# Expert dot products in two halves of 512 columns, in an adaLN decoder step with PEER retrieval

**Trace summary.** One profiled execution on the slowest core, in us unless ns is written; L12 is line 12 of the kernel. 1 busy time (PEld: TensorE's weight loads), 2 busy tenths in 40 slices (PEclk: granted clock), 3 DMA queues, 4 the chain that ended last, 5 costly groups with the idle time before them and its releaser, 6 DMA issues.

```text
span 2175.6 us, 25747 instructions
## 1 busy us (share of the span) xinstructions
PE 1560.5 (72%) x9280; PEld 764.9 (35%) x9280; DVE 1321.9 (61%) x3189; ACT 353.1 (16%) x934; POOL 1190.8 (55%) x1097
## 2 busy tenths in 40 slices
PE   5873768776578699878584899888877751564665
PEld 2453234431234346524341456535423310111111
DVE  1369876787867455486666656487875336534342
ACT  0211121111122111112131211121312110010011
POOL 0023666475776645466636545477665356654755
PEclk8887879887788797988777897987978785766778
DMA  9868989998999999999959799999997998999998
GB/s 358 314 237 335 374 313 352 387 400 345 351 350 359 351 379 371 358 409 335 359 189 343 247 372 389 384 343 340 357 339 287 345 317 334 396 419 367 376 338 300
DMA packets 213941, 751.57 MB, mean 345 GB/s; under 512 B 27236, under 2 KB 35628, under 8 KB 213816
## 3 DMA queue, kind: packets, MB, share of 16 engines
q0 software_dynamic: 155136, 564.20, 69.0%
q1 hardware_dynamic: 58680, 185.72, 22.1%
HBM read 747.74 MB, written 2.10 MB: 345 GB/s over the span
## 4 chain that ended last, share of the span: by engine, by line
PE 42%; DVE 14%; DMA 14%; issue 13%; POOL 7%; another core or an unknown queue 7%; ACT 2%; SPq 1%; DVEq 0%; ACTq 0%; POOLq 0%
PE yacc L1275 13%; DMA vring<-in_peer_v,expert 6%; POOL uring L814 4%; DVE uring L2047 3%; POOL vring L814 3%; PE pp L1126 3%; PE pp L1037 3%; PE pq L1126 2%; PE pp L1063 2%; PE ps L871 2%; PE ps L1161 2%; DMA uring<-in_peer_u,expert 2%; PE ps L934 1%; DMA wring<-in_sg_w_in 1%
## 5 line engine op out<-in xcount | busy, mean ns | idle before, releaser
L814 POOL DMA_INDIRECT uring<-in_peer_u,expert x512 | 580.8, 1134 | 479.3 <-DVE dots L2047 195.9
L1275 PE MATMUL yacc<-vring,diag 64*64 64x512 f32 x4096 | 653.9, 720 | 212.0 <-DMA vring<-in_peer_v,expert 88.9
L814 POOL DMA_INDIRECT vring<-in_peer_v,expert x512 | 537.4, 1050 | 451.7 <-PE yacc L1275 276.6
L2047 DVE CUSTOM_DVE_ANT_0 uring<-uring,h 128x1024 f32<-128x1024 f32 x512 | 614.6, 1226 | 196.1 <-DMA uring<-in_peer_u,expert 170.8
L1275 PEld LDWEIGHTS yacc<-vring,diag 64*64 64x64 f32 x4096 | 157.3, 152 | 564.0 <-issue 372.9
L1567 ACT ACTIVATE diag<-cst,wts 128x64 f32<-128x64 f32 (+1 forms) x528 | 155.2, 338 | 489.2 <-PE yacc L1275 240.3
L1063 PE MATMUL pp<-hT,wring 128*128 128x128 f32 x1024 | 130.2, 290 | 8.0 <-DMA wring<-in_peer_w_q 4.7
L1063 PEld LDWEIGHTS pp<-hT,wring 128*128 128x128 f32 x1024 | 125.9, 205 | 25.2 <-issue 23.3
L1930 DVE TENSOR_REDUCE arena<-arena 128x16 f32<-128x1024 f32 x64 | 77.9, 1216 | 81.9 <-ACT arena L1506 72.1
L1126 PE MATMUL pp<-w_uk,arena 128*128 128x512 f32 x128 | 77.9, 699 | 12.4 <-issue 12.4
L1318 ACT ACTIVATE arena<-ps 128x512 f32<-128x512 f32 (+6 forms) x77 | 39.8, 532 | 272.7 <-remote 99.4
(11 more groups left out here) (306 smaller groups left out, 1868.9 us busy)
## 6 DMA issues: line engine op xcount, KB each, us to landing
wring<-in_peer_w_q SPq DMA_DIRECT2D x48, 1024.0 KB
wring<-in_sg_w_in SPq DMA_DIRECT2D x48, 768.0 KB
wring<-in_w_mod SPq DMA_DIRECT2D x35, 1024.0 KB
wring<-in_sg_w_out SPq DMA_DIRECT2D x18, 1024.0 KB
uring<-in_w_mod SPq DMA_DIRECT2D x9, 1024.0 KB, 12.1
wring<-in_mla_w_o SPq DMA_DIRECT2D x9, 1024.0 KB
uring<-in_peer_u,expert POOLq DMA_INDIRECT x512
vring<-in_peer_v,expert POOLq DMA_INDIRECT x512
```

The lines of the kernel that those rows point to most:

```text
L814: pool.indirect_dma_start(ring[:, slot % RING, :], None, table[n // 3], bass.IndirectOffsetOnAxis(ap=idx, axis=0)).then_inc(land[slot % RI ...
L1275: last = pe.matmul(yacc[64 * q:64 * q + 64, r], diag[at, slot % RING, :], v[at, 512 * q:512 * q + 512], start=first, stop=final)
L2047: dve.tensor_tensor_reduce(u, u, rows_h[:, :], 1.0, 0.0, ALU.mult, ALU.add, dots[:, p % 2, i:i + 1]).then_inc(u_used, 1)
```

**Old kernel.**

| what | before |
|---|---|
| median of 3 runs (lowest to highest) | 2158.46 us (2154.9 to 2168.82) |
| profiled execution, its own time | 2177.43 us |
| its span | 2175.6 us |
| TensorE (matmul) busy | 1560.5 us, 72% |
| VectorE busy | 1321.9 us, 61% |
| GpSimd busy | 1190.8 us, 55% |
| ScalarE busy | 353.1 us, 16% |
| DMA | 751.57 MB, mean 345 GB/s; gathers and other software queues 69.0% of 16 engines, hardware queues 22.1% |

**Computes.**

```python
idx = e1 * N_KEYS + e2
g = jax.nn.softmax(top, axis=-1).astype(xt.dtype)
act = jax.nn.gelu(jnp.einsum('thkd,td->thk', u_tab[idx], xt))
return jnp.einsum('thk,thkd->td', g * act, v_tab[idx])
```

**Patch.** Each dot becomes two instructions, over columns 0 to 511 and 512 to 1023, each with a partial sum of its own in `dots`, which gets one more dimension. The buffer is given back after the second. At the start of the GELU of each step one addition over the step's 16 (or 8) columns joins the partial sums. The tables are the same.

```diff
-        dots, wts = sb("dots", [P, 2, TOPK]), sb("wts", [P, 2, TOPK])
+        dots, wts = sb("dots", [P, 2, 2, TOPK]), sb("wts", [P, 2, TOPK])
...
                 u = uring[:, g % RING, :]
-                dve.tensor_tensor_reduce(u, u, rows_h[:, :], 1.0, 0.0, ALU.mult, ALU.add,
-                                         dots[:, p % 2, i:i + 1]).then_inc(u_used, 1)
+                for half in range(2):
+                    at = slice(D // 2 * half, D // 2 * (half + 1))
+                    last = dve.tensor_tensor_reduce(u[:, at], u[:, at], rows_h[:, at], 1.0, 0.0, ALU.mult, ALU.add,
+                                                    dots[:, p % 2, half, i:i + 1])
+                last.then_inc(u_used, 1)
...
                 dve.wait_ge(u_used, SLOT0[p + 1])
-                d = dots[:, p % 2, 0:m]
+                d = dots[:, p % 2, 0, 0:m]
+                chain(tt(d, d, dots[:, p % 2, 1, 0:m], ALU.add))
```

**After the run.** Slower: a run takes 2.0% more time than it did.

The changed kernel took 2209.04 us in the median of 10 runs (2193.97 to 2213.98), the kernel before 2158.57 us in 10 runs (2153.83 to 2179.44). The ratio is 1.0203, with a 95% interval of 1.0167 to 1.0239: 2.0% slower, 44 us by the ratio. The prediction was 2168 us, at most 2190.

The account below looks back on a forecast made before the run. The gathers, not VectorE, were taken to bound the kernel. A tenth of 56 us (6 us) plus a third of up to 15 us for later freed buffers made about 10 us more: 2168 us, range 2153 to 2190.

Parts of the forecast that it names:

- the price on VectorE: Split dots: 1.24 us each, 0.09 us more, about 48 us over 528 slots; added sums about 8 us.
- the length of the instructions: Half dots on VectorE: priced by added time only, with no term for their being shorter; columns read and bytes gathered unchanged.
- a tenth: Dots on the chain that ended last: about 65 of their 634 us, so 6 of VectorE's added 56 us reach the end.
- later freed buffers: Gathers of u waiting for dots: buffers freed some 0.3 us later, up to 15 us together, a third counted.
- The forecast way to the other side: DMA engines: slightly later u gathers leave them to v rows TensorE waits for; about 2145 us; over 1% faster given 0.04.

**Why the prediction was wrong.**

**The cause, as far as it is shown.** Cutting each of the 528 dots into two instructions of 512 columns costs about 44 us, 2.0%, by itself: without the addition per head the kernel was as slow (1.97%), and with the dots moved to other places in VectorE's order of work the halves cost 44 us again (2297.09 against 2253.26 us). The cost has two parts that were seen apart. The larger goes with short instructions: with two parts of 472 columns and no time added (1.14 us a dot against 1.15) the kernel was 1.2% slower (0.8% to 1.7%), about 27 us. The smaller was seen with parts of 960 and 64 columns, which take the same 1.23 us a dot as the halves: 0.8% slower (0.4% to 1.2%), about 17 us. These add up to the 2.0% within their intervals. The smaller part I read as the price of more VectorE time in the loop from dot to gather, since a kernel with as much time taken away gained as much (below); no run has the second instruction of that length apart from its time. How short instructions cost the larger part is open.

**What held: the price on VectorE.** I forecast 1.24 us for a dot in two halves from the length of another operation over 512 columns, and 8 us for the additions. The timeline shows 1.23 us and 7 us, and VectorE's busy time grew by 45 us. (The small operations by which I priced the addition start 0.10 to 0.27 us apart in the timeline before, at 904.13, 904.40 and 904.50 us with the next dot at 904.70, and not 0.17 to 0.27 as I wrote; the sum hardly changes.) The fixed cost per instruction is in the rows: 1226 ns over 1024 columns and 689 ns over 512 leave about 0.15 us that does not shrink with the columns. The Trainium skill, in "VectorE: DVE Perf Modes", section "The TRN2 errata", says that an operation on SBUF pays a fixed latency per instruction and that many small tiles pay it each; the trace agrees.

**The step that failed: the length of the instructions had no term.** I priced the halves by VectorE's time alone, as if two short instructions did to the rest of the kernel what one long instruction of the same time does. All four kernels with parts of 512 or 472 columns in place of a long one, with the order of work as it was and nothing added on GpSimd, were slower: the halves with and without the addition by 2.0%, two parts of 472 columns by 1.2% with no more VectorE time, and one part of 512 columns by 1.0% with 279 us less of it. The term that I put at nothing was about 27 us (16 to 37 by the interval), the greater part of the 44, and no bound of the range allowed for it. The number of instructions alone is not the reason: parts of 960 and 64 columns are as many, and cost 0.8% with their added time.

**A step that was too low: a tenth.** I counted a tenth of VectorE's added 56 us, because the dots held 3% of the span on the chain that ended last, a tenth of their busy time, and let 5 us for later freed buffers come to it: 10 us in all. Parts of 960 and 64 columns, with the same added time, cost about 17 us (8 to 26 by the interval). A kernel whose dots were 0.08 us shorter, over 944 columns, gained about 17 us (0.8%, or 7 to 27 us). Both say that about a third of a small change in the dots' time reached the end (by the intervals a sixth to six tenths). My 10 us lies at the low end of both intervals, so this step alone would not have taken the time out of the range. Why the chain's share was too small is not shown; I take it that one chain gives what ended last once, and does not count the places where a little more delay makes the dots last. GpSimd's wait for dots to free u buffers, 195.9 us before, of which I let 5 us count, is no measure of it either: it was 207.9 us with the dots 0.08 us shorter, and 234.3 us with dots of half the length. The rate holds for small steps only: with the dots over 512 columns VectorE had 279 us less to do, and the kernel was 1.0% slower. There a tenth of the time would have made it 2130 us, and that was as wrong as counting all of it.

**What the short parts change that can be seen, and what it isn't.** GpSimd's gathers of u fell from 1134 to 1009 ns, those of v from 1050 to 995 ns. A gather is held up by a dot that runs beside it: in the trace before, gathers that overlap no dot took 0.96 us in the mean, those that overlap one 1.26 us (u) and 1.19 us (v); with the halves it was 0.96, 1.04 and 1.04 us. The length of the dot's parts is not all there is to it: with two parts of 472 columns the gathers took 1046 and 1014 ns, nearly as with 960 and 64 columns (1058 and 1026). The Trainium skill, in "SBUF — State Buffer", section "Who interferes with whom", says that a VectorE instruction with two inputs in SBUF contends with a GpSimd instruction that reads SBUF; the trace agrees, and the sign is in favour of the halves. It brought nothing: GpSimd's work on gathers fell by 93 us and its two largest waits, for free buffers, grew by 96. That the earlier issue of the gathers harms is not borne out either: with 0.11 us put in front of every gather, the halves were 3.4% slower, against 2.0% without, though on another chip.

In the trace of the changed kernel no other engine's own instructions became slower in a way that would pay for the 27 us (TensorE was busy for 1565.3 us against 1560.5, ScalarE for 352.6 against 353.1), and the DMA engines carried the same bytes (751.64 against 751.57 MB) at the same rate (344 against 345 GB/s). TensorE's granted clock is too small a cause: its mean over the runs that the ratio compares was 0.809 with two parts of 472 columns and 0.814 in the kernel before beside them, and 0.6% of TensorE's 1558.5 busy us is about 10 us, an estimate from above that takes all of it to reach the end; the lower clock may as well follow from the longer waits. What is left is waits, and one of them sets the short parts apart: TensorE's idle time for which the profile names no cause was 150 to 162 us in the four kernels with whole dots or a long part and 199 to 237 us in the five with short ones, all with the dots in their places (133 against 256 us with the dots up to four places later). Some 32 us of that is one wait that the profile of the kernel before puts down to ScalarE, and no run settles what comes first in the rest. The kernels that leave products or partial sums out compute other values and may choose other experts in the second layer. That was not varied by itself, but leaving out the second partial sums alone left the cost of the halves as it was (1.97% against 2.03%), and leaving out 80 columns made the kernel faster.

**The forecast way to the other side** was that later gathers of u leave the DMA engines to the rows of v. TensorE did wait less for v rows (72.7 us against 88.9, and its weight loads 158.0 against 179.3), but the time did not come down with it.

**A lost fit does not explain it.** The tables that order the work were made for whole dots, and a table with the dots up to four places later cost 4.4% with the kernel otherwise unchanged. The halves' cost on it was still 1.9%, so it does not rest on that fit. Whether a table made for the halves would win some of it back was not tried.

**What to carry to other kernels.**

In a loop of few buffers that runs through three engines, the chain's share of a group of instructions need not be what a longer group costs: here it was a tenth against about a third (a sixth to six tenths), and the waits for freed buffers did not tell the rate either. Small steps of a length in both directions (0.08 us here, by leaving columns out or by an uneven cut) measure the rate in two runs, and it must not be carried to large steps. Before splitting an instruction, measure the split at equal engine time as well, since its length can matter on its own.

**What the runs showed of the hardware that was not expected.**

A memset of one column behind a dot cost VectorE 0.01 us from start to start, although it is 0.06 us long: it fits behind the start of the next dot, as the read of the accumulator does. GpSimd's indirect gather of u took 0.12 us less in the mean with dots in halves of 512 columns (1009 against 1134 ns), and a gather beside no dot took 0.96 us in both kernels. And an order of work shifted by up to four places for one engine's units cost 4.4%, twice what the change did.
